# A streaming-encoder block on eight cores: first-stage weights reordered, memory projection behind the first gates

### What is the reference?

```python
mk, mv = jnp.split(rms_norm(mem, mem_norm_g) @ mem_w_kv, 2, axis=-1)
mk = rms_norm(mk per head, mem_k_norm_g)
u = rms_norm(x, norm_g[i]) @ w_in[kind][j]
u_mix, u_memq, u_gate = jnp.split(u, [MIXER_IN[kind], MIXER_IN[kind] + MEM_WIDTH], axis=-1)
y_mix = sliding_window_sink_attention(u_mix, a_q_norm_g[j], a_k_norm_g[j], a_sink[j])
y_mem = memory_cross_attention(u_memq, mem_q_norm_g[i], mk, mv)
y = jnp.concatenate([y_mix, y_mem], axis=-1) * jax.nn.silu(u_gate)
x = x + y @ w_out[i]
```

### What does the change do?

It runs the units in another order (`ORDER`), so that a unit of Q0 comes second and G0 before MEM; the tables are rewritten by place j instead of unit u. The first unit still comes in halves, all others whole, and x in pieces of one, one, two, two and two slices. The constants are loaded ahead of the sixth place, and the bias products stand in slots 10, 12 and 14. In KV and Q0 both tiles of a step are done pass by pass in its first slot. The memory's loads come two to four units later; its tokens lie in the gate buffer instead of the query buffer. GpSimd keeps four weight subtractions (places 20, 21, 23, 34).

```diff
+ORDER = ([0, 4, 1, 2, 3, 5, 6, 7] + list(range(8, 12)) + list(range(16, 20)) + list(range(12, 16))
+         + list(range(20, UNITS)))
+PLACE = {u: j for j, u in enumerate(ORDER)}
+STEP_ORDER = [2 * u + i for u in ORDER for i in range(2)]
+X_LOADS = ((0,), (1,), (2, 3), (4, 5), (6, 7))
...
-QK_AT = {QK_START + WIN_GAP * u: u for u in range(WIN_UNITS)}
+QK_AT = {49: 0, 54: 1, 59: 2, 66: 3, 72: 4, 78: 5, 81: 6, 90: 7, 96: 8, 101: 9, 106: 10, 111: 11}
-PV_AT = {q + PV_LAG: u for q, u in QK_AT.items() if u in PV_UNITS}
+PV_AT = {66: 0, 71: 1, 76: 2, 86: 3, 89: 4, 95: 5, 98: 6, 105: 7, 118: 9, 128: 11}
-KEYS_AT = {35: 0, 36: 1}
-HALO_AT = 34
+KEYS_AT = {31: 0, 36: 1}
+HALO_AT = 33
-MK_AT = {75: 0, 81: 1}
+MK_AT = {91: 0, 92: 1}
-HI_AT = {4 * u - 10: u for u in range(KV_UNITS, UNITS)}
+HI_AT = {10: 5, 14: 6, 18: 7, 22: 8, 26: 9, 30: 10, 34: 11, 38: 12, 42: 13, 46: 14, 50: 15, 54: 16, 58: 17, 62: 18, 66: 19,
...
+LO_AT = {13: 5, 17: 6, 21: 7, 25: 8, 29: 9, 33: 10, 37: 11, 40: 12, 45: 13, 49: 14, 53: 15, 57: 16, 61: 17, 65: 18, 69: 19,
...
+POOL_LO_AT = {73: 20, 78: 21, 84: 23, 128: 34}
-BIAS_AT = {31: 2, 41: 1, 43: 0}
-X_STATS_AT = {12: 0, 13: 1, 18: 2}
+BIAS_AT = {10: 2, 12: 1, 14: 0}
+X_STATS_AT = {11: 0, 12: 1, 13: 2}
-MEM_STATS_AT = {28: 3, 33: 4}
+MEM_STATS_AT = {53: 3, 59: 4}
-SQUARE_AT = {16: (KV, 0), 17: (KV, 1), 31: (Q0, 0), 32: (Q0, 1), 47: (Q1, 0), 48: (Q1, 1), 65: (MEM, 0), 67: (MEM, 1)}
-SUMS_AT = {q + (4 if st[0] == KV else 1): st for q, st in SQUARE_AT.items()}
+SQUARE_AT = {19: (KV, 0), 20: (KV, 1), 32: (Q0, 0), 33: (Q0, 1), 48: (Q1, 0), 49: (Q1, 1), 81: (MEM, 0), 84: (MEM, 1)}
+SUMS_AT = {20: (KV, 0), 21: (KV, 1), 33: (Q0, 0), 34: (Q0, 1), 49: (Q1, 0), 50: (Q1, 1), 82: (MEM, 0), 83: (MEM, 1)}
-X_POWER_AT, MEM_POWER_AT = 22, 44
-NORM_AT = {26: (KV, 0), 27: (KV, 1), 35: (Q0, 0), 37: (Q0, 1), 56: (Q1, 0), 58: (Q1, 1), 72: (MEM, 0), 76: (MEM, 1)}
+X_POWER_AT, MEM_POWER_AT = 18, 62
+NORM_AT = {26: (KV, 0), 30: (KV, 1), 35: (Q0, 0), 37: (Q0, 1), 56: (Q1, 0), 58: (Q1, 1), 89: (MEM, 0), 92: (MEM, 1)}
-Z_AT = {80: 0, 82: 1, 98: 2, 99: 3, 104: 4}
+Z_AT = {64: 0, 66: 1, 98: 2, 99: 3, 104: 4}
-SILU_AT = {83: 0, 86: 1, 104: 2, 105: 3, 107: 4}
+SILU_AT = {67: 0, 69: 1, 104: 2, 105: 3, 107: 4}
...
+            load_x(0)
+            load_half(0)
+            load_x(1)
+            load_half(1)
+            load_unit(1)
+            load_x(2)
+            load_unit(2)
+            load_x(3)
+            load_unit(3)
+            load_x(4)
             load_unit(4)
+            for dst, src in ((ident[:], ident_d), (gn[:], gains), (snk[:], sink), (slope_dist[:], alibi)):
+                sp.dma_start(dst, src).then_inc(const_full, 16)
             load_unit(5)
             for t in range(TILES):
                 sp.dma_start(x_tok[:, t, :], x_d[t * P:(t + 1) * P, :]).then_inc(tok_full[t], 16)
+            sp.dma_start(un[64:128].rearrange("p a b -> p (a b)"), halo_d).then_inc(tok_full[2], 16)
             load_unit(6)
...
+            load_unit(7)
+            for j in range(8, UNITS):
+                load_unit(j)
+                if 9 <= j < 13:
...
+                if 13 <= j < 15:
+                    t = j - 13
+                    if t == 0:
+                        sp.wait_ge(x_lo, KT)
                     sp.dma_start(mem_tok[:, t, :], mem_d[t * P:(t + 1) * P, :]).then_inc(tok_full[3 + t], 16)
...
+                    if s in (KV, Q0):
+                        for a, b in PASSES if t == 0 else ():
+                            if (a, b) == (0, 0) and (m < 2 or n % 2 == 0):
+                                pe.wait_ge(w_hi, hi_count(place, n % 2))
+                            elif (a, b) == (1, 0) and s == KV:
+                                pe.wait_ge(x_lo, k + 1)
+                            elif (a, b) == (0, 1) and (m < 2 or n % 2 == 0):
...
+                            for tile in range(2):
+                                last = pe.matmul(acc[acc_bank(n, tile)][:], x_part(k, a, slice(tile * P, (tile + 1) * P)),
+                                                 weights(n, b, slice(0, 512)), start=(k == 0 and (a, b) == PASSES[0]),
+                                                 stop=(k == KT - 1 and (a, b) == PASSES[-1]))
...
+                    elif s in (Q1, MEM):
+                        if k == 0:
+                            pe.wait_ge(evac_done, EVAC_DONE[{Q1: KV, MEM: Q1}[s], t])
...
-                                pe.wait_ge(evac_done, EVAC_DONE[Q1, t])
+                                pe.wait_ge(evac_done, EVAC_DONE[Q0, t])
                             elif s == G1:
-                                pe.wait_ge(evac_done, EVAC_DONE[MEM, t])
+                                pe.wait_ge(z_set, t + 1)
```

More of the change, by code:

```diff
@@ L76 @@
 TURN = {key: i for i, key in enumerate(TURNS)}
-HI_AT = {4 * u - 10: u for u in range(KV_UNITS, UNITS)}
-LO_AT = {4 * u - {11: 8, 13: 5}.get(u, 7): u for u in range(KV_UNITS, UNITS)}
-POOL_LO_AT = {q - 1: u for q, u in LO_AT.items() if 34 < q < 128 and ((q - 1 - QK_START) % WIN_GAP == 0 or q == 41)}
-POOL_UNITS = sorted(POOL_LO_AT.values())
-BIAS_AT = {31: 2, 41: 1, 43: 0}
-X_STATS_AT = {12: 0, 13: 1, 18: 2}
-MEM_HI_AT = {43: 0, 45: 1, 47: 2, 48: 3, 49: 4, 51: 5, 53: 6, 55: 7}
-MEM_LO_AT = {45: 0, 47: 1, 48: 2, 50: 3, 51: 4, 53: 5, 55: 6, 57: 7}
@@ L132, in acc_bank, with unit_over, hi_count, lo_count @@
         return t + 2 if n % 2 == 0 else 1 - t
-    return 0 if s == G2 else t + 2 * (SLICES.index(s) % 2)
-def unit_over(u):
-    ends = [s // 2 - 1 for s in SLICES[1:]]
-    return None if u in ends else sum(v not in ends for v in range(u + 1))
+    return 0 if s == G2 else t + 2 * (s in (Q0, G0, G1))
+def unit_over(j):
+    ends = {PLACE[s // 2 - 1] for s in SLICES[1:]}
+    return None if j in ends else sum(v not in ends for v in range(j + 1))
+def hi_count(j, half=1):
+    return half + 1 if j == 0 else j + 2
+def lo_count(j, half=1):
+    return half + 1 if j == 0 else 2 + sum(v not in POOL_UNITS for v in range(1, j + 1))
 def win_unit(u):
@@ L236, in encoder_layer @@
         const_full = sem("const_full")
-        xT_full = [sem(f"xT_full{k}") for k in range(KT)]
-        kv_full = [sem(f"kv_full{k}") for k in range(KT)]
+        xT_full = [sem(f"xT_full{i}") for i in range(len(X_LOADS))]
+        first_full = [sem(f"first_full{i}") for i in range(2)]
         raw_full = [sem(f"raw_full{i}") for i in range(RAW_RING)]
@@ L296, in y_turn, with wait_x, wait_lo, wait_raw @@
             return turn_place(PV_AT, u), "y"
-        def wait_lo(eng, u):
-            if u in POOL_UNITS:
-                eng.wait_ge(w_lo_pool, POOL_UNITS.index(u) + 1)
-            else:
-                eng.wait_ge(w_lo, KT + sum(v not in POOL_UNITS for v in range(KV_UNITS, u + 1)))
-        def wait_unit_over(eng, u):
-            over = unit_over(u)
+        def wait_x(eng, k):
+            eng.wait_ge(xT_full[next(i for i, ks in enumerate(X_LOADS) if k in ks)], 16)
+        def wait_lo(eng, j):
+            if j in POOL_UNITS:
+                eng.wait_ge(w_lo_pool, POOL_UNITS.index(j) + 1)
+            else:
+                eng.wait_ge(w_lo, lo_count(j))
+        def wait_raw(eng, j):
+            eng.wait_ge(raw_full[j % RAW_RING], 16 * (j // RAW_RING + (j % RAW_RING > 0)))
+        def wait_unit_over(eng, j):
+            over = unit_over(j)
             if over is None:
-                n = 2 * u + 1
-                s = slice_of(n)
+                s = slice_of(2 * ORDER[j] + 1)
                 eng.wait_ge(acc_done, ACC_DONE["halo"] if s == KV else ACC_DONE[s, 0 if s == G2 else 1])
@@ L449, in token_stats @@
                     act.wait_ge(x_sq, col)
-                act.activation(squares[rows], src, ACT.Square, scale=D_MODEL ** -0.5,
+                act.activation(squares[rows] if col < 3 else src, src, ACT.Square, scale=D_MODEL ** -0.5,
                                accum_out=xss[rows, col:col + 1]).then_inc(x_sq, 1)
@@ L567, in _, with x_split_lo @@
         def _(dve):
-            for k in range(KT):
+            def x_split_lo(k):
                 dve.wait_ge(x_hi, k + 1)
@@ L913, in weights @@
             def weights(n, part, cols):
-                return ws[:, (n // 2) % W_RING, part, (n % 2) * 512 + cols.start:(n % 2) * 512 + cols.stop]
+                return ws[:, PLACE[n // 2] % W_RING, part, (n % 2) * 512 + cols.start:(n % 2) * 512 + cols.stop]
             pe.wait_ge(cleared, 6)
@@ L919, in _ @@
                 pe.matmul(turn[TURN_BANKS - 1][:, 0:P], ones[:], ones[:], start=True, stop=True)
-            for n in range(STEPS):
+            for m, n in enumerate(STEP_ORDER):
                 s = slice_of(n)
                 step = n - s
-                if s != KV and n % 2 == 0:
-                    wait_lo(pe, n // 2)
+                place = m // 2
+                if s not in (KV, Q0) and n % 2 == 0:
+                    wait_lo(pe, place)
                 if s == MEM:
@@ L981, in _ @@
                         final = k == KT - 1
-                    if final:
```

(1 more changed line is left out.)

180 lines of the change are left out of this document (108 added, 72 removed).

### What does the profiler show before the change?

How to read it: one execution, slowest core, us unless ns; L and a number is a source line. 1 busy time by engine, 2 the same in 40 slices (tenths; PEclk the granted TensorE clock), 3 DMA queues, 4 the chain that set the end, 5 groups by cost and what they waited for, 6 DMA issues and landing times.

```text
span 157.2 us, 2325 instructions; the slowest of 8 cores (155.0 to 157.2 us)
## 1 busy us (share of the span) xinstructions
PE 139.7 (89%) x777; PEld 117.2 (75%) x777; DVE 125.0 (79%) x275; ACT 99.4 (63%) x215; POOL 65.8 (42%) x48
## 2 busy tenths in 40 slices
PE   6899998766698509999999999999999999999991
PEld 6668776543576308788899999999999887888880
DVE  0577660588989999897699989999999999994433
ACT  4575666592999800956799296876879766754100
POOL 1000000049298963815432820579085749850000
PEclk9999999999999975899999999999999999999998
DMA  4999999999975501544430444431336441400007
GB/s 114 239 272 284 339 313 224 386 223 377 342 238 159 170 2 31 240 133 131 133 120 16 138 133 135 134 92 58 122 133 187 165 146 41 138 0 0 0 0 267
DMA packets 9306, 25.06 MB, mean 159 GB/s; under 512 B 1296, under 2 KB 2576, under 8 KB 9296
## 3 DMA queue, kind: packets, MB, share of 16 engines
q1 hardware_dynamic: 9296, 24.93, 50.1%
HBM read 23.87 MB, written 1.05 MB: 159 GB/s over the span
## 4 chain that ended last, share of the span: by engine, by line
DVE 41%; PE 23%; SPq 9%; DMA 9%; ACT 6%; issue 6%; POOL 5%
PE acc L957 11%; DMA raw<-in_w 9%; DVE w_split L667 7%; PE acc L945 7%; DVE p_score L627 6%; DVE gate L798 4%; POOL ur L394 4%; ACT p_score L477 3%; DVE y L648 3%; PE sc L836 3%; SPq L334 3%; SPq L332 2%; DVE gate L601 2%; DVE pT L653 2%; ACT w_split L489 2%
## 5 line engine op out<-in xcount | busy, mean ns | idle before, releaser
L945 PE MATMUL acc<-w_split,xn 128*128 128x512 f32 x144 | 38.9, 408 | 5.2 <-DVE w_split L667 3.3
L667 DVE TENSOR_TENSOR w_split<-raw,w_split 128x1024 fp32r<-128x1024 f32 x24 | 32.5, 1355 | 8.9 <-ACT w_split L489 8.8
L489 ACT ACTIVATE w_split<-raw 128x1024 fp32r<-128x1024 f32 x32 | 33.4, 1050 | 5.2 <-DMA raw<-in_w 5.0
L945 PEld LDWEIGHTS acc<-w_split,xn 128*128 128x128 f32 x144 | 25.7, 191 | 14.0 <-DVE w_split L667 4.4
L976 PE MATMUL acc<-xn,w_split 128*128 128x256 f32 x240 | 33.5, 287 | 0.0
L976 PEld LDWEIGHTS acc<-xn,w_split 128*128 128x128 f32 x240 | 30.5, 191 | 1.1
L477 ACT ACTIVATE p_score<-p_score,nmax 128x128 f32<-128x128 f32 (+1 forms) x40 | 16.4, 412 | 20.4 <-DVE nmax L627 20.3
L957 PE MATMUL acc<-w_split,y_split 128*128 128x512 f32 x120 | 28.9, 392 | 0.0
L413 POOL TENSOR_TENSOR p_score<-p_score,rinv 128x512 f32<-128x512 f32 x12 | 17.2, 1433 | 25.2 <-DVE rinv L663 25.2
L957 PEld LDWEIGHTS acc<-w_split,y_split 128*128 128x128 f32 x120 | 22.0, 188 | 4.3
L418 POOL TENSOR_TENSOR w_split<-raw,w_split 128x1024 fp32r<-128x1024 f32 x8 | 21.0, 2626 | 0.6 <-ACT w_split L489 0.6
(11 more groups left out here) (97 smaller groups left out, 194.9 us busy)
## 6 DMA issues: line engine op xcount, KB each, us to landing
raw<-in_w SPq DMA_DIRECT2D x32, 512.0 KB, 4.6
raw<-in_w SPq DMA_DIRECT2D x8, 256.0 KB, 7.2
gate<-in_xT SPq DMA_DIRECT2D x7, 160.0 KB, 6.5
x_tok<-in_x SPq DMA_DIRECT2D x2, 512.0 KB, 11.7
y<-in_memT SPq DMA_DIRECT2D x4, 256.0 KB, 14.7
...
```

The lines of the kernel that those rows point to most:

```text
L489: act.activation(ws[:, u % W_RING, 0, :], raw[:, u % RAW_RING, :], ACT.Copy).then_inc(w_hi, 1)
L667: dve.tensor_tensor(ws[:, u % W_RING, 1, :], raw[:, u % RAW_RING, :], ws[:, u % W_RING, 0, :].bitcast(F32), ALU.subtract).then_inc(w_lo, 1)
L945: last = pe.matmul(bank[:], tok, weights(n, b, slice(0, 512)), start=(k == 0 and (a, b) == PASSES[0]), stop=(k == KT - 1 and (a, b) == PAS ...
```

### How fast was the old version?

| | us |
|---|---|
| median of 3 runs | 158.9 |
| lowest, highest | 158.02, 159.96 |
| span of the profiled execution, slowest core (6) | 157.2 |
| fastest core's span (5) | 155.0 |
| busy: tensor, vector, scalar, GpSimd | 139.7, 125.0, 99.4, 65.8 |

### What was expected?

Early on, unit 7's landing and then a row of vector work bound the kernel; later both engines are full. 157.2 - 5.4 - 0.8 - 2.5 + 1.0 = 149.5, plus 1.7 around the span, 151.2 us; range 147.0 to 157.0.

### Did it help?

The kernel now needs 2.8% less time.

The changed kernel takes 154.23 us (median of four, 153.96 to 154.98) where the kernel before took 158.66 beside it on the same chip (158.02 to 159.96): a ratio of 0.972, with a 95% interval of 0.967 to 0.977. That is 2.8% faster; the forecast was 151.2 us. Executions in which the cores of one die ran at a lower granted clock, some 5 to 9% longer, are left out of all times and ratios here. The profiled execution took 153.99 us around a slowest core of 152.2.

A forecast was written before the change was run, and what follows sets the result against it.

The forecast's parts named there:

- The hole: Tensor engine mostly idle from 50 to 59 us, first scores waiting for the vector engine's late copy of turned queries.
- Part 1: First-stage loads: larger cuts bring unit 7 in at 28.5 instead of 30.75, 2.2 us sooner, bounds 0 and 4.4.
- The 211 and 348 GB/s: Landing rates of small pieces and of mostly 512 KB pieces in the first loads, taken to show larger cuts land sooner.
- Mixing at nothing: First stage: giving the tensor engine a first-query unit early was costed at no gain, up to 3.2 us otherwise.
- Part 2: Unit 7 to first scores: shorter vector row, scores at 53.3 for 58.72, 5.4 us less; slot 48 done, 0.8 more.
- the earlier of the two roads: First scores by the vector engine at 52.9, against 53.3 by the tensor engine; the later counted.
- Part 3: Behind the hole: without it the clock stays up, so matmuls and first scores get 2.5 us back; bound 0.
- one rival: Clock falls elsewhere: two waits of about 2 us between 34 and 40 us give 2.5 us back, 153.7; chance 0.07.
- Part 4: Three 1.9 us GpSimd bias products move into first-stage vector idle time: cost 0, the hold moved and not removed.
- Part 5: Memory projection behind the first gates: slot 92 wait and fuller vector queue cost 1.0 us together, bounds 0 and 3.
- The wait at slot 92: Second memory tile's transposes need a vector-engine norm done in the same slot: a new wait, bounds 0 and 3 us.
- the rival of the vector engine as the bound behind the scores: Behind the first scores, longer subtractions and the memory norm overfill the vector engine: 3.7 us more, 154.9; chance 0.16.

The follow-up runs named there:

- e5: Changed kernel with the old cuts of the first loads (x in eight transfers, units of places 1 to 3 in halves), new order kept: 155.84 us, ratio 0.981.
- e6: Changed kernel with first-stage units in their old order (key/value weights first, then first queries'), new cuts kept: 154.96 us, ratio 0.975.
- e1: Changed kernel with the three bias products back behind the first stage, in slots 31, 41 and 43: 157.40 us, ratio 0.989 to the kernel before.
- e7: Changed kernel with the key/value and halo norm ahead of the splits of places 6 and 7 (the early norm): 152.55 us, ratio 0.961.
- e12: Changed kernel with four more weight subtractions back on GpSimd, eight in all: 155.27 us, ratio 0.981.
- e9: Early key/value norm kernel plus 14 unread matmuls on ones ahead of the tensor engine's wait for place 6's unit: 152.93 us, ratio 0.967.
- e4: Changed kernel with the memory norm's powers in slots 84 and 85 and its second norm in slot 90: 154.92 us, ratio 0.969.
- e8: Changed kernel with two vector-engine weight subtractions (units of slots 96 and 100) moved behind the second memory norm: 156.36 us, ratio 0.983.
- e11: Early key/value norm kernel with the memory norm earlier and two weight subtractions later, both together: 154.02 us, ratio 0.973.
- e13: Early key/value norm kernel with one vector-engine subtraction (unit of slot 76) moved behind the last second-query copy: 153.26 us, ratio 0.961.

### Why was the prediction right, and where it missed?

Of the 7.7 us that were forecast, 4.4 came. The hole, its cause and its end were right; the sizes of parts 1 and 5 were not, and one of part 2 came right by luck.

**Part 1, the step that failed first.** Unit 7 was forecast at 28.5, half of a bound of 4.4 us sooner. On core 1 it is split at 29.35. Over the cores its split lies at a median of 29.6 us before (28.7 to 30.75) and 29.3 after, 0.25 us sooner. Two things were wrong. The 211 and 348 GB/s were counted from landings, and the queues moved 272 and 322 in the same two stretches (core 6): part of what landed in the second had been moved in the first. So the small pieces were not as slow as they looked, and the larger cuts are worth 0.4 us at unit 7 (e5), if anything, and not 2.2. And core 6, from which all rows came, was the one core whose unit 7 came nearly a microsecond behind the others. Mixing at nothing is borne out, as far as e6 can tell.

**Part 2** came out on core 1 nearly step by step: from unit 7 to the halo's join 10.9 us (11), from there to the first scores 13.9 (13.8), the vector row done 23.7 us behind unit 7 (24.4). But the 13.8 were right by luck. The transposes, taken at 2.1 us, overlap the matmuls behind them and add 1.05 by their starts, and the lower clock behind the joins, which the sum has at nothing, costs about as much as they save (nine matmuls in 3.70 us). Core 5 has a clock of 1.00 there, needs 2.32 us for these nine, and then waits for the vector engine's copy, which the forecast had as the earlier of the two roads:

```profile
40.30 2.32 PE L1041 MATMUL acc<-w_split,xn 128*128 128x512 f32 x9
...
53.38 1.13 PE L915 MATMUL sc<-kT,qT 64*128 64x128 f32 x8 [0.55 <-DVE qT L863]
```

So the 0.8 us that the first scores miss are unit 7's on core 1, and the clock's on core 6, where unit 7 came at 28.6, as forecast, and the first scores still at 54.59. That the products made the hole is shown by e1. What the prediction did not see is that the joins need not be there: the vector engine idles for 6.55 us ahead of them (e7).

**Part 3** got its 2.5 us to the tenth, 21.45 to 18.19 with slot 48 in it, but the clock was only one of two ways to that number. Core 0 before had a granted clock of 1.00 from 50 to 78 us, and took nearly the same 21.12 us. Its tensor engine, and its vector engine and GpSimd beside each other:

```profile
59.17 3.01 PE L945 MATMUL acc<-w_split,y_split 128*128 128x512 f32 x12 [0.65 <-DVE y_split L680]
63.08 1.16 PE L836 MATMUL sc<-kT,qT 64*128 64x128 f32 x8 [0.90 <-DVE y_split L680]
```

```profile
55.28 2.35 POOL L418 TENSOR_TENSOR w_split<-raw,w_split 128x1024 fp32r<-128x1024 f32 x1
55.58 3.14 DVE L667 TENSOR_TENSOR w_split<-raw,w_split 128x1024 fp32r<-128x1024 f32 x1
```

There it waits for the vector row, in which a subtraction of 1.2 us took 3.14 beside a weight subtraction on GpSimd that the change has moved away. With one back in slot 60, the median core of e12 takes 1.0 us more in this stretch.

And the clock did fall elsewhere, as one rival said: behind the joins at 36 to 40 us, which is its own case, and behind the 3.27 us wait. From the halo's join to the first scores, cores 2 and 5, with a clock of 1.00 behind it, need 13.1 us, core 3 the same, and cores 0, 1, 4, 6 and 7 need 13.9 to 15.1. At the end this does not show: core 6, the latest at the first scores, is at slot 96 at 107.80, core 5 at 108.01 (part 5). Taking away the first fall gained nothing either, with the early norm (e9).

**Part 4** was right on time and price: the products end at 26.24 inside idle time, and putting them back costs 2.6 us by the ratios (e1). They still hold vector work there: on cores 0 and 3 two subtractions take 5.72 and 5.74 us beside them. So the hold was moved and not removed, but the vector engine then idles for 2.73 and 4.46 us, and no cost shows.

**Part 5, the second miss.** From slot 66 to 96 the change needs 1.9 to 2.9 us more over the eight cores (35.0 to 36.1, for 33.2 to 33.3), where 1.0 was taken with a bound of 3. The wait at slot 92 was named and is 1.31 us. The rest, with 0.82 us at slot 72 on the cores that come early, is the vector queue, whose part was costed at next to nothing: the vector engine was given 3.9 us to spare from 70 to 131 us, but the memory norm went to slots where nothing is spare, and the first gates to slots 64 to 69, where the vector engine is busy for 3.97 of 4.00 us (core 3, 72 to 76 us). It is a queue in which work moved is work waited for a few slots later (e4, e8, e11, e13), and in which GpSimd's help is largely paid back, in holds such as that of e12. This is the rival of the vector engine as the bound behind the scores, at less than its price.

It also says where gains of the first stage go. In the change, a core that reaches the first scores at 53.4 (core 5) needs 26.6 us to slot 72, and one that comes at 54.6 (core 6) 25.2; the mean of the eight is 25.9. In e7 all come early, and all need 26.4 to 26.6: some 0.7 of the 3 us are given back there. The same holds for the cores of the change that lost time to the lower clock. What it would bring to take a vector step out of this queue, and not move it, was not tried, so the full price of this bound stays open.
